# Residual normalization between the two halves of an expert's rows, spread over 24 of the second experts' passes

## What was changed

The first experts do the same operations in the same passes, but between the copies of the two halves. In the second experts the two operations of each tile are taken apart, so that 32 operations stand between the halves of passes 5 to 28, two in every third pass and one in the others. The loads of the tiles come four passes earlier, that of the last norm's rows five passes later.

```diff
             def experts(l, haff_i, middle, hook):
...
                     if e + 1 < NE:
                         T(e + 1, 0)
+                    middle(e)
+                    if e + 1 < NE:
                         T(e + 1, 1)
                     if e < NE:
                         up(e)
...
-            def hook0(e):
+            def middle0(e):
                 if 0 <= e - 2 < NT:
                     affine(0, e - 2, x[:, e - 2, :])
+
+            def hook0(e):
...
-            def hook1(e):
-                if 0 <= e - 8 < NT:
-                    dve.wait_ge(*ld_x.at("b", e - 8))
-                    affine(2, e - 8, x[:, e - 8, :])
-
-            experts(1, 3, hook1)
+            def middle1(e):
+                for o in range(2 * NT):
+                    if 5 + 3 * o // 4 == e:
+                        t = o // 2
+                        xa = x[:, t, :]
+                        if o % 2 == 0:
+                            dve.wait_ge(*ld_x.at("b", t))
+                            dve(dve.queue.scalar_tensor_tensor(out=xa, in0=xa, scalar=mvt[:, t, 0:1], in1=A1[:], op0=ALU.subtract,
+                                                     op1=ALU.mult)).then_inc(*dve_affine.next(2, t, "centered"))
+                        else:
+                            dve.wait_ge(*dve_affine.at(2, t, "centered"))
+                            dve(dve.queue.scalar_tensor_tensor(out=xa, in0=xa, scalar=rstdt[:, t:t + 1], in1=A0[:], op0=ALU.mult,
+                                                     op1=ALU.add)).then_inc(*dve_affine.next(2, t))
+
+            experts(1, 3, middle1, lambda e: None)
...
             def hook1(e):
-                t = e - 6
+                t = e - 2
...
-                if e == NT + 9:
+                if e == NT + 14:
                     sp.wait_ge(*dve_affine.at(2, NT - 1))
                     load_aset(3)
```

More of the change, by code:

```diff
@@ L1655, in dve_program, with experts @@
             yield from dense_dve(dve, 0)
-            def experts(l, haff_i, hook):
+            def experts(l, haff_i, middle, hook):
                 def T(e, half):
@@ L1740, in hook0 @@
                     prepare()
-            experts(0, 1, hook0)
+            experts(0, 1, middle0, hook0)
             def v_norm(t, cbs):
```

## The program it belongs to

```python
for i in range(2):                         # two layers
    h = x * (1 + sc_m) + sh_m
    y = attention(h) if i == 0 else chunked_gating(h)
    x = layer_norm(ALPHA * x + (1 + gt_m) * y, g[i, 0], b[i, 0])
    h = x * (1 + sc_f) + sh_f
    y = moe(h)                             # 32 experts, 2 for each token
    x = layer_norm(ALPHA * x + (1 + gt_f) * y, g[i, 1], b[i, 1])
```

## Where the time went without the edit

| | us |
|---|---|
| median of 3 runs (lowest, highest) | 2005.13 (1992.14, 2021.5) |
| the profiled execution's own time | 2009.31 |
| its span, core 1 (the slowest; others from 1983.6) | 2008.3 |
| second experts' passes and their first gathers, from the trace | about 1600 to 1910 |
| TensorE's waits for VectorE's `sb_hT` copies in 1600 to 1930 | 56.7, in 20 waits |
| TensorE's waits for expert weights in 1600 to 1930 | 10.1 |
| TensorE's waits for expert weights in 650 to 1000 (most of the first experts) | 74.1 |
| its waits for VectorE's `sb_hT` copies there | 24.2 |

### Profiler output for the unedited kernel

How to read it: one execution, slowest core, us unless ns; L and a number is a source line. 1 busy time by engine, 2 the same in 40 slices (tenths; PEclk the granted TensorE clock), 3 DMA queues, 4 the chain that set the end, 5 groups by cost and what they waited for, 6 DMA issues and landing times.

```text
span 2008.3 us, 26112 instructions; the slowest of 8 cores (1983.6 to 2008.3 us)
## 1 busy us (share of the span) xinstructions
PE 1273.0 (63%) x9655; PEld 779.9 (39%) x9655; DVE 1220.1 (61%) x2519; ACT 646.5 (32%) x1255; POOL 556.3 (28%) x642
## 2 busy tenths in 40 slices
PE   1578768886116667557069998888794086777700
PEld 1344444443015445445024443434342064555500
DVE  3356566765417666465177767676667265777579
ACT  1345445543102222112034343435343032222233
POOL 2131101121324344333201101121113154445245
PEclk9889899997559888779579999899897598888955
DMA  9989998989958999989996899989979859988895
GB/s 155 187 169 133 98 130 107 124 121 85 101 104 199 249 251 242 234 207 216 204 203 95 156 167 144 157 134 136 156 111 144 205 143 291 282 263 230 255 317 215
DMA packets 115783, 357.40 MB, mean 178 GB/s; under 512 B 33705, under 2 KB 33705, under 8 KB 110645
## 3 DMA queue, kind: packets, MB, share of 16 engines
q0 software_dynamic: 74064, 194.72, 63.1%
q1 hardware_dynamic: 41578, 160.85, 26.2%
HBM read 449.25 MB, written 160.58 MB: 304 GB/s over the span
## 4 chain that ended last, share of the span: by engine, by line
DMA 35%; DVE 29%; PE 25%; issue 5%; ACT 2%; POOL 1%; another core or an unknown queue 1%; SPq 0%; DVEq 0%; POOLq 0%; ACTq 0%
DMA sb_W<-moe_w 9%; PE bank L925 7%; DMA sb_W<-ys 5%; DMA xd<-sb_hT 5%; PE bank L678 5%; DMA tab<-sb_tokid,sb_idx 4%; DMA sb_A<-adaP 3%; DMA ys<-sb_hT,sb_slots 3%; DMA sb_W<-attn_w_qkvP 2%; PE bank L1028 2%; DVE sb_hT L1682 2%; DVE sb_x L1840 2%; PE bank L907 2%; PE bank L775 2%; PE bank L939 2%
## 5 line engine op out<-in xcount | busy, mean ns | idle before, releaser
L925 PE MATMUL bank<-sb_hT,sb_W 128*128 128x256 bf16 x1984 | 290.4, 310 | 91.4 <-DMA sb_W<-moe_w 85.8
L925 PEld LDWEIGHTS bank<-sb_hT,sb_W 128*128 128x128 bf16 x1984 | 215.1, 111 | 138.3 <-issue 91.2
L1214 ACT ACTIVATE sb_hT<-bank,sb_H 128x256 bf16<-128x256 f32 x256 | 130.4, 561 | 379.7 <-PE bank L907 372.6
L1662 DVE TENSOR_SCALAR sb_hT<-bank,sb_H 128x256 bf16<-128x256 f32 x256 | 127.2, 539 | 156.9 <-PE bank L907 141.4
L1865 POOL TENSOR_TENSOR sb_rstdt<-sb_mvt,sb_eps_t 128x1 f32<-128x1 f32 x48 | 8.9, 186 | 529.6 <-DVE sb_mvt L1431 529.6
L907 PE MATMUL bank<-sb_ident,sb_hT 128*128 128x128 bf16 x512 | 49.1, 242 | 150.2 <-DMA sb_hT<-xh,sb_slots 109.2
L1028 PE MATMUL bank<-sb_W,sb_Z 128*128 128x512 bf16 x512 | 132.1, 405 | 0.0
L1997 POOL DMA_INDIRECT ys<-sb_hT,sb_slots x88 | 102.5, 1165 | 99.6 <-DVE sb_hT L1682 84.9
L980 PE MATMUL bank<-sb_x,sb_Z 128*128 128x512 bf16 x512 | 124.4, 387 | 5.0 <-ACT sb_Z L1137 2.7
L991 PE MATMUL bank<-sb_x,sb_Z 128*128 128x512 bf16 x512 | 122.3, 382 | 5.3 <-DMA sb_x<-gmlp_w_inP 5.3
L939 PE MATMUL bank<-sb_W,sb_R 128*128 128x512 bf16 x496 | 120.3, 385 | 0.2 <-DVE sb_hT L1682 0.2
(11 more groups left out here) (274 smaller groups left out, 2809.1 us busy)
## 6 DMA issues: line engine op xcount, KB each, us to landing
wb<-moe_w POOLq DMA_DIRECT2D x38, 1536.0 KB, 21.4
sb_W<-wb SPq DMA_DIRECT2D x36, 1536.0 KB
sb_W<-moe_w POOLq DMA_DIRECT2D x26, 1536.0 KB, 66.5
sb_W<-ys SPq DMA_DIRECT2D x64, 512.0 KB, 11.0
sb_A<-adaP POOLq DMA_DIRECT2D x30, 512.0 KB, 11.1
sb_x<-xin SPq DMA_DIRECT2D x16, 512.0 KB, 8.1
xd<-sb_x SPq DMA_DIRECT2D x16, 512.0 KB, 12.8
sb_x<-gmlp_w_inP POOLq DMA_DIRECT2D x8, 1024.0 KB, 28.3
```

The lines of the kernel that those rows point to most:

```text
L925: ins = pe(pe.queue.matmul(banks[b][:, f * 256:(f + 1) * 256], wgu[:, k, fc:fc + 128], hTe[i][:, k, :], start=(k == 0), stop=(k == 7)))
L1214: ins = act(act.queue.activation(out=hTe[e % 2][:, k, :], in_=banks[0][:, k2 * 256:(k2 + 1) * 256], func=AF.Identity, scale=H1[haff][:, k: ...
L1662: ins = dve(dve.queue.tensor_scalar(out=hTe[e % 2][:, k, :], in0=banks[1][:, k2 * 256:(k2 + 1) * 256], scalar1=H1[haff_i][:, k:k + 1], sca ...
```

## Expected

Transfers were taken to bound the second experts' passes at about 9.1 us, set at 8.9; gains of 9 us in passes 5 to 28, some 4 elsewhere and 2 at most in the first experts gave 1990 us, range 1968 to 2008.

## On the chip

New time over old: 0.9933, so faster.

| | before | after |
|---|---|---|
| median of 20 runs each, us | 2004.97 | 1991.86 |
| lowest, highest | 1991.97, 2045.92 | 1979.61, 2018.06 |
| the profiled execution's own time; span of its slowest core | 2009.31; 2008.3 | 1984.63; 1983.6 |

The ratio is 0.9933, 95% interval 0.9909 to 0.9957: a small gain, clear of noise. The ratio leaves out the executions in which one die's clock was lower; the medians of the table do not.

The account below looks back on a forecast made before the run.

Parts of the forecast that it names:

- 4 from the other passes of the second experts: Second experts' passes that have no stall: some 4 us more gained, on top of the 9 us.
- VectorE's order holds back passes 8 to 23: Second experts: copies and norm before the bank-freeing copy idle TensorE 2.72 us a pass, with passes at 10.3 us.
- 6.5 had been worked out for TensorE alone: Second experts: TensorE alone would fall from 10.3 by 2.72 + 1.16 to 6.5 us a pass.
- the 38 us that the engines alone would gain: Passes 5 to 28, second experts: 223 us falling to 185 if only the engines set the pace.
- 7.7 us a pass: Second experts, engines' side: VectorE's work of 6.9 us, 7.8 where two norm operations stand together, with small gaps.
- The 223 us before: Passes 5 to 28 before the change: about 16 x 10.3 + 8 x 7.3 us, the 7.3 estimated.
- Shorter passes will wait there: Second experts: scatters behind a float32 load take 30.33 us; result buffers come free after three passes, 31 us.
- The other bound: Second experts: DMA engines busy 0.88 at 258 GB/s, so at best about 9.1 us a pass.
- 8.9 us a pass, a gain of 9 us: Passes 5 to 28, second experts: 24 x 8.9 = 214 us, a bit under the 9.1 us transfer bound.
- The load of the last norm's rows: Tail: its late load might hold up the tail, part of a slower end at about 2018 us.
- The tile loads, four passes earlier: Second experts: put passes a bit under 9.1 us; delaying float32 weights of expert 3 and 7, about 2018 us.
- The first experts: 2 us at most: First experts: 24.2 us of VectorE waits turn into weight waits, for a gain of 2 us at most.

## Looking back

### Why the prediction was right, and where it was not

The prediction was 1990 us in a range of 1968 to 2008, with 0.89 on a change within 2%; 1991.86 us and a ratio of 0.9933 were measured. The time was right, and so was the main argument, that VectorE's order costs TensorE much and that transfers would take most of the gain back. Which transfers, and two terms of the sum, were not. That the time came within 2 us all the same was partly luck: the sum had 9 us from passes 5 to 28 and 4 from the other passes of the second experts, and the profiled executions gained 5.6 there and 5.9 in the others, the latter mostly by a load that had been seen as a risk.

**The main cause.** The change takes away TensorE's waits for VectorE's copies in the second experts, 49.5 to 11.3 us, and the float32 weights of every fourth expert take them back: waits for weights rise from 16.8 to 56.2 us. Those weights can be loaded only when the expert four before is done, with two full passes left before they are needed. While passes took 10.3 us, that left 20.4 to 20.7 us on the core looked at, and most of the loads, 14.6 us in the median from issue to landing, were there in time. With passes of 6.3 us without a wait 13.8 us or less are left, and the loads take 25.4 (means over the cores traced: 18.5 and 23.0). TensorE waits for the rest, and as the next such load is issued only 15.0 us after the waiting matmul has started, four passes take 39.2 us (mean of the cores over passes 8 to 24) where they took 42.4 before. With these loads replaced by bfloat16 ones in both kernels, the change was worth 33.4 us instead of 13.1 (1961.89 to 1928.52 us), and TensorE's waits for weights in the second experts fell to 0.8 us (mean).

**VectorE's order holds back passes 8 to 23: right.** A wait of 2.72 us and slow matmuls behind it were to vanish; a pass without a wait took 6.3 us after, where 6.5 had been worked out for TensorE alone. Of the 38 us that the engines alone would gain in passes 5 to 28, 22.1 us (215.2 to 193.1) came once the float32 loads were out of the way, and 31.6 us (276.9 to 245.3) over passes 0 to 31; 7.7 us a pass was too low, 8.4 were measured. The 223 us before were too low as well: passes 5 to 28 took 229.4, since those without a norm took 8.5 us each and not the estimated 7.3.

**What takes it back: the step that failed.** "Shorter passes will wait there", at result buffers still being scattered, was wrong: VectorE's waits for scatters in passes 5 to 24 only went from 1.7 to 3.7 us. The prediction named the float32 load as what scatters queue behind, and 10.1 us of waits for weights in the second experts stood in its own numbers, but it did not ask whether the load lands within two quick passes. Scatter buffers did become the limit, with 25.3 us, once the loads were replaced. The other bound, that the same bytes fit at best into 88% of the time, was nearer: on core 5 the DMA share rose from 0.91 to 0.96. But it counts bytes, and a float32 load takes all engines about 9 us of time, a bfloat16 one about 5 (estimates from the queues' shares); with the float32 loads replaced, 313 GB/s went through at a share of 0.96 where the changed kernel moved 266. That the quick passes' own transfers are what slows the float32 load from 14.6 to 25.4 us fits the share of 0.96, and was not tested by itself; nor was the load's size tested apart from its conversion.

**8.9 us a pass, a gain of 9 us: too much.** Passes 5 to 28 took 223.8 us after, 9.7 us each over these 23, and gained 5.6 us. The 8.9 had been set below the prediction's own bound of 9.1 from the DMA share. What was gained came with the clock more than with the waits, whose sum stayed at 66.3 and 67.5 us: TensorE was 14.1 us less busy for the same matmuls (220.2 to 206.1 us over the second experts), with 88% of its busy time at the higher granted clock instead of 77%.

**The load of the last norm's rows: a gain where a risk was seen.** It was named as what might hold up the tail. The tail is 2.2 us longer, but passes 28 to 31 are 6.8 us shorter, as the 1 MB of rows no longer competes with scatters in pass 25. Moved alone, this load cut VectorE's waits for scatters from 8.0 to 1.1 us and the time by 4 us, ratio 0.9979 (0.9949 to 1.0008); the trace shows it, the total only suggests it.

**The tile loads, four passes earlier.** The prediction took a bit off the time of a pass for them and, in its worst case, saw harm. Alone they gave 1.0017 (0.9992 to 1.0042), and the change without them 0.9913 (0.9885 to 0.9940), not worse than with them.

**The first experts: 2 us at most.** Right as far as can be told. Half of the waits for VectorE went (44.7 to 22.7 us) and weight waits grew by the same 22.0, as said. Moved alone, this part gave 0.9977 (0.9945 to 1.0009), about 4 us; 2 lies within it. Over all profiled executions the first experts' passes took 341.1 us in the mean of six kernels without this part and 339.1 in five with it, so the 5.6 us between the two main executions (346.1 and 340.5) overstate it.

**What stays open.** With the second experts' norm cut to one column of 1,024 the kernel took 1981.62 us against 1982.74, ratio 1.0003 (0.9976 to 1.0031), though passes 0 to 31 of its profiled execution took 283.1 us, less than the 289.0 of the kernel before and the 286.2 of the one in which only the first experts were changed. Its waits for weights rose to 55.0 us as with the change, and four passes took 40.8 us, so the float32 loads hold it too. The rows' load in pass 25, which that kernel keeps, explains about 4 us of its distance to the changed one; why less work on VectorE is not at least as good as spread work was not settled.

### What to carry to other kernels

When a stall is taken out of a loop, compare the slowest load's landing time with the passes that will be left between its slot's release and its use: here two of 6.3 us against a load of 25.4 us. Allow for its landing later than it did before (14.6 us here). A load that converts float32 on its way cost the DMA engines about 9 us here where one of the same written size without conversion cost about 5 (estimates). And a large transfer that nobody needs soon is better kept out of the passes in which result buffers are scarce: moving 1 MB by five passes, a change of one number, took 6.9 us off VectorE's waits for scatters and some 4 us off the time, though the interval of that ratio holds 1.

### What the runs showed of the hardware

Weights of 1.5 MB in bfloat16, read as 3 MB of float32 and converted on the way by GpSimd's queue, landed after 25.4 us (median on one core) beside the traffic of quick passes, and after 14.6 us beside that of passes of 10.3 us; read as bfloat16 without conversion, in the same queue, they took 17.7 us beside quick passes, and the kernel was as fast within 6 us as with the sync engine's queue (1934.4 and 1928.52 us, on chips on which the kernel before took 1982.74 and 1982.41). The Trainium skill, "DMA: Bandwidth & Descriptors", section "SWDGE vs HWDGE vs iDMA", states that a cast during a transfer can only be done by GpSimd's software queue; every converting load of experts' weights in this case stands in that queue, and none was tried elsewhere.

The sixteen gate-and-up matmuls took 1.91 us in a pass without a wait and mostly 3.5 to 3.6 us behind a wait of 10 us or more. The mean granted clock over 1620 to 1840 us was 0.85 before and 0.83 after, a mix of stretches at 1.2 and 2.4 GHz; but of TensorE's busy time in the second experts 77% fell in stretches at 2.4 GHz before and 88% after. With waits for VectorE and for weights of 66.3 us, mostly some twenty short ones, it was busy for 220.2 us; with 67.5 us, mostly seven longer ones, for 206.1.
